# Last chunk of an up-projection given the wide operand of its neighbours, with a bank wait moved to the last combination

## The chip, the cores and the metric

The kernel runs on one core of a Trainium2 chip. The metric is the device time of one execution in microseconds. A core has TensorE (matmuls and weight loads), VectorE, ScalarE, GpSimd and SyncE, which run their own instruction streams and wait for each other through semaphores; transfers run on 16 DMA engines.

## The reference

One decoder layer over 512 tokens, width 2048. Attention groups come first. The part that matters here is the feed-forward half:

```python
def conv_glu_ffn(h, w_up, conv_w, conv_b, w_down):
    u = h @ w_up                          # 512 x 2048 by 2048 x 11264
    c = depthwise causal conv, width 3, over tokens, + conv_b
    gate, val = jnp.split(c, 2, axis=-1)
    return (jax.nn.gelu(gate, approximate=True) * val) @ w_down   # 5632 x 2048
```

## The kernel before

The up-projection is computed in 22 chunks (CHUNKS), each of 256 gate and 256 value columns. A chunk takes h and its weights as 2 by 2 blocks and forms seven block products in place of eight (P1 to P7, with the Strassen-Winograd sums S1 to S4 of h and T1 to T4 of the weights). Every product comes in two halves f of 128 columns, so a chunk has 14 steps s = 2p + f, in the order P1, P2, P6, P5, P7, P3, P4. Each step runs over 8 k. The product with float32 accuracy is made from high and low parts: high by high, high by low and low by high.

There are two forms of a step. Chunks in PAIRED use `two`: the high and low parts of h lie side by side, so one matmul of the high weights runs over 512 columns (high and low of h), and a second one of the low weights over 256. The bank then holds two 256-column halves which have to be added. The other chunks use `three_more`: three matmuls over 256 columns, and the bank holds the sum already.

The seven products are combined by VectorE out of PSUM banks: c11, c22, c21, and, in the paired form only, c12 (L2061), which adds the second half of bank x onto what ScalarE copied (L1444). In the paired form c11, c22 and c21 are operations over 512 columns, each followed by a fold that adds the two halves (L2034); in the other form they are single operations over 256 columns (L2017, L2023, L2027). ScalarE takes snapshots of bank x between the products that share it (snap_paired L1441 over 512 columns, snap L1462 over 256).

VectorE's order is written out by hand in after(w), which runs once for each step, behind a wait for hp_used, the count of finished steps. It has, in this order: sums for the down-projection (sums_a, L1927), the low half of the weights of the step four ahead (hp_to_lo, L1906 or L1903), the convolution taps of the chunk before (L2068, L2071), its product and the sums of its left operand, then the combinations, then the low halves of left operands (item_to_lo, L1912). c11 stands at step 5 of a paired chunk and at step 10 of another:

```python
if s == (5 if c in PAIRED else 10) and c > 0:
    for half in range(2):
        (c11_paired if c in PAIRED else c11)(c, half)
if c in PAIRED and s in (11, 12):
    c12(c, s - 11)
```

c22 follows at steps 8 and 9, c21 at steps 12 and 13. ScalarE's after(w) makes the high halves four steps ahead, takes the snapshots and begins the convolution of the chunk that ends, once the combinations are there.

Behind chunk 21 the down-projection begins without a pause. Its step d has two half-products, e = 2d (products p3 and p7) and e = 2d + 1 (p1 and p5), each product for m = 0 and 1 with three matmuls over 512 columns. Its banks are those of the up-projection under other names: p1 writes the banks that held x (ring 0 and 1), and p5 the ones of c21 (side 2 and 3). bank_free says what the first product in each bank waits for. VectorE makes the low halves for the down-projection, the sums of its weight blocks, and the taps of chunk 21, in the same list.

SyncE issues the weight loads, each behind the split that frees its buffer; GpSimd issues three accumulating transfers for each chunk from chunk 3 on, that make T1, T3 and T4.

Of the kernel before, what the change touches and what calls it, by code (L numbers as in the profile page):

```python
# [73 lines left out]
CHUNKS = FT // 2  # L74
N_PROD = 7
HPS = 2 * N_PROD
PAIRED = range(3, CHUNKS - 1)
H_DOWN = CHUNKS * HPS
N_PAIRS = FT // 2
N_PASS = 4  # L80
# [29 lines left out]
def snap_count(c, i, f):  # L110

    return SNAPS.index((c, i, f)) + 1 if (c, i, f) in SNAPS else 8 * c + 2 * i + f + 1
# [79 lines left out]
def keep_count(n, what, m):  # L192
    return KEEPS.index((n, what, m)) + 1


def sum_count(n, what, m):
    return SUMS.index((n, what, m)) + 1
# [221 lines left out]
def build(nc, x, mem, rel_bias, w_in, a_sinks, w_mem_kv, w_out, g_mix_post, w_up, w_down, g_ffn_post,  # L419
# [13 lines left out]
    with ExitStack() as ctx:  # L433
# [9 lines left out]
        def sem(name):  # L443
            return ctx.enter_context(nc.semaphore(name))
# [140 lines left out]
        t4_in, c12_done, c11_folded = sem("t4_in"), sem("c12_done"), sem("c11_folded")  # L585
        c21_folded, c22_folded = sem("c21_folded"), sem("c22_folded")
        c11_kept = sem("c11_kept")
        snap_done, c11_done, c22_done, c21_done = sem("snap_done"), sem("c11_done"), sem("c22_done"), sem("c21_done")
# [63 lines left out]
        def bank_width(c):  # L652
            return S if c in PAIRED else HALF_S

        def folds(c, f):

            return 2 * (c - PAIRED[0]) + f + 1

# [23 lines left out]
        def t_count(c, name):  # L682

            if c < PAIRED[0]:
                order = ("T1", "T3", "T2", "T4") if c == 0 else ("T1", "T2", "T3", "T4")
                return 4 * c + order.index(name) + 1
            return 4 * PAIRED[0] + c - PAIRED[0] + 1

        def t_ready(c, name):

            if c >= PAIRED[0] and name != "T2":
                return {"T1": t1_in, "T3": t3_in, "T4": t4_in}[name], 16 * (c - PAIRED[0] + 1)
            return t_done, t_count(c, name)
# [1573 lines left out]
        def _(pe):  # L2267
# [313 lines left out]
            def bank_free(v, name, m):  # L2581

                if v == 0:
                    {"p3": lambda: pe.wait_ge(snap_done, snap_count(1, 3, m)),
                     "p7": lambda: pe.wait_ge(c11_done, 2 * (CHUNKS - 1) + m + 1),
                     "p1": lambda: pe.wait_ge(snap_done, snap_count(CHUNKS - 1, 3, m)),
                     "p5": lambda: pe.wait_ge(c21_done, 2 * (CHUNKS - 1) + m + 1)}[name]()
                else:
                    kept = {(1, "p3"): (0, "12"), (1, "p7"): (0, "21"), (1, "p1"): (0, "11"),
                            (2, "p6"): (1, "12"), (2, "p2"): (1, "21"), (2, "p4"): (1, "11")}.get((v, name))  # L2590
                    last = {(1, "p5"): (0, "22a"), (3, "p6"): (1, "22a"), (3, "p2"): (0, "11"),
                            (3, "p4"): (0, "21b")}.get((v, name))
                    if kept:
                        pe.wait_ge(f_kept, keep_count(*kept, m))
                    if last:
                        pe.wait_ge(f_summed, sum_count(*last, m))
# [5 lines left out]
            def down_product(d, name, m):  # L2602

                v, p = pass_pair(d)
                j = d % N_PAIRS
                if j == 0:
                    bank_free(v, name, m)
                half, at = {"p3": (0, 0), "p7": (0, 1), "p1": (1, 0), "p5": (1, 1),
                            "p6": (0, 1), "p2": (0, 0), "p4": (1, 0)}[name]
                op = {"p1": 0, "p3": 1, "p7": 2, "p5": 3, "p6": 0, "p2": 1, "p4": 2}[name]  # L2610
                hi, lo = left_op("AB"[v // 2], p, op, m)
                w_hi_, w_lo_ = [x[:, at * BLK:(at + 1) * BLK] for x in half_at(HALF_ORDER.index((d, half)))]
                return three(bank_of(v, name, m)[:, :], hi, lo, w_hi_, w_lo_, j == 0, j == N_PAIRS - 1)
# [56 lines left out]
```

## Time and profile before

| what | value |
|---|---|
| median of 3 runs | 2002.81 us (2002.68 to 2005.13) |
| profiled execution, its own time | 2000.05 us |
| its span, first to last instruction | 1998.1 us |
| mean granted TensorE clock | 0.998 |
| TensorE busy | 1966.3 us, 98% |
| VectorE busy | 1475.0 us, 74% |
| ScalarE busy | 1012.6 us, 51% |
| chunk 21, TensorE's first to last step | 1517.47 to 1557.79 us |
| start of the down-projection | 1557.79 us |

Times are microseconds from the start of the span. A busy TensorE is not one at its peak, since the ends of pipelined matmuls are modelled and overlap; the distance between starts is what a matmul costs in a stream. The same holds for VectorE: its operations are shown with a tail that overlaps the next one's start, so costs are taken from start to start.

### The profile page before, as it was taken

The numbers are of one execution on the slowest core, as the hardware profiler recorded it, in microseconds if no ns is written. First come the engines' busy times: TensorE is split into PE (matmuls) and PEld (weight loads), VectorE is DVE, ScalarE is ACT, GpSimd is POOL, SyncE is SP. The second block draws the span as 40 slices with busy tenths as digits, with TensorE's granted clock in tenths as the row PEclk, the third lists the DMA queues.
The fourth block names the chain that finished last, engine by engine and source line by source line (L and its number), as shares of the span: only waits on it lengthen the run. The fifth ranks groups of instructions, "written<-read, shape, count | busy, mean of one in ns | idle before, by whom it ended". The sixth has DMA issues, their size and how long they took to land.

```text
span 1998.1 us, 27810 instructions
## 1 busy us (share of the span) xinstructions
PE 1966.3 (98%) x10408; PEld 1678.4 (84%) x10408; DVE 1475.0 (74%) x2044; ACT 1012.6 (51%) x1539; POOL 55.1 (3%) x65
## 2 busy tenths in 40 slices
PE   8999999999999999999999999999999999999998
PEld 6888888888887889888888888888889887888786
DVE  4343544445436899788888888888888998889888
ACT  6442323435435764555555555555555655555454
POOL 0000000000000000000000000000000000000000
PEclk9999999999999999999999999999999999999999
DMA  9462322221646534777877787887786997877675
GB/s 383 147 223 94 102 90 64 85 64 64 241 133 200 185 121 162 195 194 209 230 198 198 216 228 192 205 227 210 200 207 193 310 323 233 276 244 242 214 265 202
DMA packets 229108, 388.02 MB, mean 194 GB/s; under 512 B 11842, under 2 KB 139970, under 8 KB 219120
## 3 DMA queue, kind: packets, MB, share of 16 engines
q1 hardware_dynamic: 219520, 320.19, 47.8%
q0 software_dynamic: 8208, 59.77, 14.9%
q10 hardware_dynamic: 1248, 6.29, 0.8%
q8 instruction: 83, 1.36, 0.3%
q14 instruction: 49, 0.40, 0.1%
HBM read 286.30 MB, written 44.07 MB: 165 GB/s over the span
## 4 chain that ended last, share of the span: by engine, by line
PE 85%; DVE 9%; issue 2%; ACT 2%; DMA 0%; DVEq 0%; ACTq 0%
PE ring L2514 15%; PE ring L2270 13%; PE ring L2272 12%; PE ring L2271 12%; PE ring L2516 8%; PE side L2514 7%; PE side L2516 3%; DVE w_lo L1906 3%; PE side L2270 3%; PE side L2271 2%; PE side L2272 2%; PE side L2346 1%; PE side L2319 1%; DVE f L2116 1%; PE side L2329 1%
## 5 line engine op out<-in xcount | busy, mean ns | idle before, releaser
L1605 DVE TENSOR_TENSOR w_lo<-raw,w_hi 128x512 fp32r<-128x512 f32 x256 | 169.5, 688 | 270.5 <-ACT w_hi L1122 270.3
L2514 PE MATMUL ring<-s,w_hi 128*128 128x512 f32 x864 | 306.2, 397 | 2.3 <-ACT snaps L1441 2.2
L1906 DVE TENSOR_TENSOR w_lo<-raw,w_hi 128x1024 fp32r<-128x1024 f32 x216 | 253.3, 1173 | 74.4 <-ACT w_hi L1332 55.9
L1906 DVE TENSOR_TENSOR w_lo<-q,w_hi 128x1024 fp32r<-128x1024 f32 x218 | 255.4, 1172 | 44.0 <-ACT w_hi L1332 27.1
L1122 ACT ACTIVATE w_hi<-raw 128x512 fp32r<-128x512 f32 x256 | 151.1, 622 | 198.2 <-PE ring L2272 193.8
L2516 PE MATMUL ring<-s,w_lo 128*128 128x256 f32 x864 | 242.0, 280 | 0.0
L1332 ACT ACTIVATE w_hi<-q 128x1024 fp32r<-128x1024 f32 x176 | 185.1, 1055 | 51.6 <-PE side L2516 46.0
L2514 PE MATMUL ring<-a,w_hi 128*128 128x512 f32 x576 | 202.6, 396 | 0.0
L2270 PE MATMUL ring<-w_hi,act_hi 128*128 128x512 f32 x488 | 193.0, 395 | 9.2 <-DVE w_lo L1605 8.7
L2514 PEld LDWEIGHTS ring<-s,w_hi 128*128 128x128 f32 x864 | 162.0, 188 | 44.3 <-ACT snaps L1441 6.2
L1332 ACT ACTIVATE w_hi<-raw 128x1024 fp32r<-128x1024 f32 x130 | 135.1, 1056 | 112.4 <-DVE raw L1609 78.4
L2272 PE MATMUL ring<-w_hi,act_lo 128*128 128x512 f32 x488 | 190.8, 391 | 0.0
L2271 PE MATMUL ring<-w_lo,act_hi 128*128 128x512 f32 x488 | 190.7, 391 | 0.0
L2516 PEld LDWEIGHTS ring<-s,w_lo 128*128 128x128 f32 x864 | 163.2, 189 | 0.0
L2516 PE MATMUL ring<-a,w_lo 128*128 128x256 f32 x576 | 161.4, 280 | 0.0
L2270 PE MATMUL ring<-act_hi,w_hi 128*128 128x512 f32 x384 | 155.2, 404 | 0.0
L2272 PE MATMUL ring<-act_hi,w_lo 128*128 128x512 f32 x384 | 150.2, 391 | 0.0
L2271 PE MATMUL ring<-act_lo,w_hi 128*128 128x512 f32 x384 | 149.5, 389 | 0.0
L1343 ACT ACTIVATE w_hi<-q 128x1024 fp32r<-128x1024 f32 x86 | 82.6, 960 | 99.8 <-PE ring L2272 47.8
L1343 ACT ACTIVATE w_hi<-raw 128x1024 fp32r<-128x1024 f32 x86 | 82.5, 960 | 94.7 <-PE ring L2272 49.3
L2514 PEld LDWEIGHTS ring<-a,w_hi 128*128 128x128 f32 x576 | 108.0, 188 | 25.6
L2270 PEld LDWEIGHTS ring<-w_hi,act_hi 128*128 128x128 f32 x488 | 92.2, 189 | 29.5 <-issue 8.5
(331 smaller groups left out, 4360.0 us busy)
## 6 DMA issues: line engine op xcount, KB each, us to landing
q<-in_w_up SPq DMA_DIRECT2D x65, 1024.0 KB, 5.4
raw<-in_w_in SPq DMA_DIRECT2D x24, 1024.0 KB, 5.2
raw<-in_w_up SPq DMA_DIRECT2D x23, 1024.0 KB, 8.3
q<-q POOLq DMA_DIRECT2D x19, 1024.0 KB, 6.9
q<-raw POOLq DMA_DIRECT2D x19, 1024.0 KB, 6.9
raw<-q POOLq DMA_DIRECT2D x19, 1024.0 KB, 7.3
q<-in_w_down SPq DMA_DIRECT2D x66, 256.0 KB, 4.7
raw<-in_w_down SPq DMA_DIRECT2D x66, 256.0 KB, 4.4
```

Of the source, the lines that this page charges most:

```text
L1122: act.activation(w_hi[:, s, r * QTR:(r + 1) * QTR], raw[:, s, r * QTR:(r + 1) * QTR], ACT.Copy).then_inc(hi_done, 1)
L1332: act.activation(hp_hi[:, h % 4, :].rearrange("p (k n) -> p k n", n=P), hp_source(h), ACT.Copy, scale=-1.0 if p == P1 else 1.0).then_inc(h ...
L1343: act.activation(half_at(e)[0], half_source(e), ACT.Copy).then_inc(hp_hi_done, 1)
L1605: dve.tensor_tensor(w_lo[:, s, q], raw[:, s, q], w_hi[:, s, q].bitcast(F32), ALU.subtract).then_inc(lo_done, 1)
L1906: dve.tensor_tensor(lo, src, hi.bitcast(F32), ALU.subtract).then_inc(hp_lo_done, 1)
L2116: dve.tensor_tensor(dst, a, b, op).then_inc(f_summed, 1)
L2270: pe.matmul(dst, a_hi_, b_hi_, start=first, stop=False)
L2271: pe.matmul(dst, a_hi_, b_lo_, start=False, stop=False)
L2272: return pe.matmul(dst, a_lo_, b_hi_, start=False, stop=last)
L2319: pe.matmul(score_ps[score_bank(n)][:, 0:nk * P], q_place(n), keys[:, k0 * P:(k0 + nk) * P], start=True, stop=True).then_inc(scores_ready, 1)
L2514: pe.matmul(bank.rearrange("p (h n) -> p h n", h=2), b_hi, hi_lo, start=first, stop=False, skip_group_check=True)
L2516: return pe.matmul(bank[:, 0:HALF_S], b_lo, hi_lo[:, 0, :], start=False, stop=last, skip_group_check=True)
```

## The change

PAIRED is widened by one, so that chunk 21, the last of the up-projection, takes the paired form. With it come the wide snapshots, the folds, c12 for this chunk, c11 at step 5 in place of step 10, and conv starts that wait for the folds. The down-projection's p1 writes the banks from which c12 of chunk 21 now reads, so it waits for c12 and no longer for ScalarE's copy alone.

```diff
-PAIRED = range(3, CHUNKS - 1)
+PAIRED = range(3, CHUNKS)
...
                 if v == 0:
                     {"p3": lambda: pe.wait_ge(snap_done, snap_count(1, 3, m)),
                      "p7": lambda: pe.wait_ge(c11_done, 2 * (CHUNKS - 1) + m + 1),
-                     "p1": lambda: pe.wait_ge(snap_done, snap_count(CHUNKS - 1, 3, m)),
+                     "p1": lambda: pe.wait_ge(c12_done, folds(CHUNKS - 1, m)),
                      "p5": lambda: pe.wait_ge(c21_done, 2 * (CHUNKS - 1) + m + 1)}[name]()
```

## Rows read from the trace of the kernel before

**Rows 1.** The page, part 1: busy time and share of the span

```profile
PE 1966.3 (98%) x10408; PEld 1678.4 (84%) x10408; DVE 1475.0 (74%) x2044; ACT 1012.6 (51%) x1539; POOL 55.1 (3%) x65
```

**Rows 2.** Windows: chunks 19, 20 and 21, and the start of the down-projection

```profile
core 0: us, PE busy (x) PEld busy (x) DVE busy (x) ACT busy (x) POOL busy (x), PEclk, DMA share, GB/s
1438.84:1477.96 39.12, 39.09 (x227) 33.94 (x226) 33.76 (x44) 21.72 (x28) 2.58 (x3) 1.00 0.79 212
1477.96:1517.47 39.51, 39.51 (x226) 34.16 (x225) 33.87 (x44) 21.72 (x28) 2.62 (x3) 1.00 0.76 203
1517.47:1557.79 40.32, 40.32 (x338) 40.32 (x337) 34.67 (x42) 23.54 (x31) 1.74 (x2) 1.00 0.77 218
...
1557.79:1601.00 43.21, 43.21 (x193) 35.64 (x192) 42.20 (x43) 25.99 (x29) 0.00 (x0) 1.00 0.87 290
```

**Rows 3.** Timeline of TensorE: start us, us, engine, line, operation

```profile
1511.82 0.40 PE L2514 MATMUL side<-a,w_hi 128*128 128x512 f32 x1
...
1517.47 0.28 PE L2520 MATMUL ring<-a,w_hi 128*128 128x256 f32 x1
...
1523.24 0.28 PE L2520 MATMUL ring<-a,w_hi 128*128 128x256 f32 x1
...
1561.22 0.39 PE L2270 MATMUL ring<-w_hi,act_hi 128*128 128x512 f32 x1
...
1562.58 0.39 PE L2270 MATMUL side<-w_hi,act_hi 128*128 128x512 f32 x1
```

**Rows 4.** Timeline of VectorE, chunk 20 (paired)

```profile
1489.44 0.74 DVE L2068 SCALAR_TENSOR_TENSOR c_gate<-u_gate,conv,c_gate 128x511 f32<-128x511 f32 x1
...
1510.93 0.68 DVE L2046 TENSOR_TENSOR snaps<-snaps,side 128x512 f32<-128x512 f32 x1
...
1511.99 1.22 DVE L1903 SCALAR_TENSOR_TENSOR w_lo<-q,w_hi 128x1024 fp32r<-128x1024 f32 x1
...
1517.21 0.42 DVE L2061 TENSOR_TENSOR u_val<-ring,u_val 128x256 f32<-128x256 f32 x1
1517.54 0.68 DVE L2053 TENSOR_TENSOR snaps<-side,snaps 128x512 f32<-128x512 f32 x1
```

**Rows 5.** Timeline of VectorE, chunk 21 and behind it

```profile
1528.66 0.74 DVE L2068 SCALAR_TENSOR_TENSOR c_gate<-u_gate,conv,c_gate 128x511 f32<-128x511 f32 x1
...
1546.47 1.22 DVE L1927 TENSOR_TENSOR q<-q 128x1024 f32<-128x1024 f32 x1
...
1550.79 1.23 DVE L1906 TENSOR_TENSOR w_lo<-q,w_hi 128x1024 fp32r<-128x1024 f32 x1 [1.61 <-ACT w_hi L1343]
1551.93 0.75 DVE L2017 TENSOR_TENSOR u_gate<-ring,snaps 128x256 f32<-128x256 f32 x2
...
1557.13 1.22 DVE L1906 TENSOR_TENSOR w_lo<-q,w_hi 128x1024 fp32r<-128x1024 f32 x1
1558.27 0.42 DVE L2027 TENSOR_TENSOR u_gate<-side,snaps 128x256 f32<-128x256 f32 x1
...
1562.01 0.42 DVE L2027 TENSOR_TENSOR u_gate<-side,snaps 128x256 f32<-128x256 f32 x1
```

**Rows 6.** Timeline of ScalarE: the first snapshot's second half, chunks 20 and 21

```profile
1486.68 0.58 ACT L1441 ACTIVATE snaps<-ring 128x512 f32<-128x512 f32 x1
...
1526.10 0.36 ACT L1462 ACTIVATE snaps<-ring 128x256 f32<-128x256 f32 x1
```

**Rows 7.** Waits of TensorE and of its weight loads, 1399 to 1620 us

```profile
PE ring L2270 <- DVE w_lo L1906: 0.3, 1, 0.3
...
PEld side L2270 <- DVE u_gate L2027: 0.2, 1, 0.2
```

**Rows 8.** The chain that ended last, in order of time: start us, us, what

```profile
1563.47 0.82 DVE w_lo L1906
...
1610.04 0.50 PE ring L2270
```

**Rows 9.** Waits of VectorE, 1650 to 1700 us

```profile
DVE w_lo L1906 <- ACT w_hi L1343: 7.5, 7, 1.6
```

## The prediction

> **What bounds the kernel now.** I read the page first, for the shares: TensorE is busy 98% of the span and VectorE 74% [rows 1]. That says only that TensorE sets the pace almost everywhere; it doesn't say how near VectorE is to setting it in the stretch that is edited. So I then read the busy time by stretch, with one window for each chunk: the last chunks with the shared wide operand take 39.12 and 39.51 us, the last chunk of all, without it, 40.32 us, and TensorE is busy in all of each. Behind them, in the first 43 us of the down-projection, VectorE is busy for 42.20 of 43.21 us [rows 2]. The reader is to see two bounds side by side: TensorE up to 1557.79, and from there a VectorE that has no room. The waits of the stretch say who gave way: TensorE waits once for a low half (0.3 us) and its weight load once for VectorE's last combination (0.2 us) [rows 7]. These are small, but they are touches: nothing that VectorE does between them can come later without TensorE feeling it. The chain of waits confirms it: from 1563.47 to 1610.04 it runs over VectorE and ScalarE and not over TensorE [rows 8]. The timelines of both engines then give the prices.
>
> **TensorE's part of the change.** A step over k in the wide form is a matmul over 512 columns and one over 256; in the narrow form it is three over 256. Columns are the same, 768. Sixteen wide steps take 1517.47 - 1511.82 = 5.65 us, sixteen narrow ones 1523.24 - 1517.47 = 5.77 us [rows 3]: 0.353 against 0.361 us. A chunk has 14 x 8 = 112 steps, so 39.5 against 40.4 us; the windows say 39.51 against 40.32. The change takes 0.8 us off TensorE's chunk, and the down-projection could begin at 1557.0 in place of 1557.79. This counts the short wait for a snapshot which the wide chunks have.
>
> In the Trainium skill, "TensorE: Matmul & The Clock Gate", section "Back-to-back issue gap", the gap between matmuls is the columns at 2.4 GHz and about 2.5 ns for each matmul. By it three matmuls become two, and 112 x 2.5 ns = 0.28 us is an estimate of the whole gain, because the columns stay: a rule that speaks against this change. The rows show more for each step than the page gives (353 and 361 ns against 325 and 328) and a larger difference, and I go by the rows.
>
> **VectorE's part, up to the tenth step.** Each combination of the wide form works on 512 columns and is followed by a fold of 256, and the combination of bank x (c12, L2061) is new. It is also moved: c11 goes from step 10 to step 5. In chunk 20, from the first tap at 1489.44 to the split behind the second c22 at 1511.99, VectorE needs 22.55 us [rows 4]. In chunk 21 the same way goes from 1528.66 to 1550.79, 22.13 us, and this holds 1.61 us of idleness at its end and one operation more, the down-projection's first sum at 1546.47, 1.14 us [rows 5]. So the wide chunk 21 needs 22.55 + 1.14 = 23.69 us. Its first tap comes a little later, because ScalarE's snapshot in front is wider (0.58 against 0.36 us) [rows 6]: 1528.66 + 0.22 + 23.69 = 1552.57 in place of 1550.79. The 1.61 us of idleness are used up, and 1.8 us are left over. The split at step 10 for the first half of the down-projection is the work that is late.
>
> **VectorE's part, from there to the last combination.** Before, VectorE goes from 1550.79 to 1563.47, 12.68 us, without idling [rows 5, 8]. An operation over 256 columns takes 0.33 us from start to start (the c12 from 1517.21 to 1517.54), and a combination over 512 with its fold 1.06 us (the second c22, 1510.93 to 1511.99) [rows 4]. Out go the two narrow c11 (the x2 at 1551.93 [rows 5]), 0.66 us. In come two c12, 0.66 us. Each of two c21 grows from 0.33 to 1.06 us, 0.73 more. Sum: 12.68 - 0.66 + 0.66 + 1.46 = 14.14 us, and 1552.57 + 14.14 = 1566.71. VectorE is then **3.2 us** behind where it was.
>
> ScalarE also gets work. Four copies grow by 0.22 us, 0.9 us in all, beside matmuls, since ScalarE waits for TensorE at most steps. Its conv starts now wait for the folds, which puts its split of half-product 4 and the last conv start behind VectorE's c21; at each point I find ScalarE done 0.4 us or more before VectorE wants the result, so I take nothing for it. If that cover is gone, 0.4 to 1 us are added, which is in the range. SyncE's queue issues the same transfers, each let go by a VectorE split or a spill, in the same order; it moves with VectorE. GpSimd's queue has the same three accumulating transfers for this chunk, which hang on splits ahead of the change.
>
> **The wait that is changed.** p1 of the down-projection now waits for c12. Before, its second matmul group begins at 1561.22, 3.43 us behind the down-projection's start [rows 3]; in the new time it would be 1557.0 + 3.43 = 1560.4. The second c12 stands behind the split that began at 1557.13 [rows 5], so it begins at 1552.57 + (1557.13 + 1.14 - 1550.79) - 0.66 + 0.33 = 1559.72 and is done at 1560.14. The wait costs nothing, by 0.3 us. Queued behind it in TensorE's order is all of the down-projection; a miss here would be swallowed by the next wait anyhow.
>
> **The wait that is late next.** p5's second group waits for the second c21 and begins at 1562.58 before, in step with VectorE, which delivers at 1562.43 [rows 3, 5]. After, TensorE would want it at 1557.0 + 4.79 = 1561.8. VectorE begins it at 1552.57 + (1562.01 - 1550.79) + 0.73 = 1564.52 and ends the 512 columns (0.68 us, as in chunk 20 [rows 4]) at 1565.2. TensorE waits 3.4 us, of which 0.8 are what it had gained: it is 2.6 us later than before.
>
> **Further on.** VectorE has no idle time until it hands over the low half at 1610.0, for which TensorE already waits 0.3 us [rows 7, 8]. VectorE arrives 3.2 us later there. TensorE would be 2.6 us late and waits for the rest, and the two meet with 3.2 us of delay, which contains the 2.6 and isn't added to it. Later in the first pass VectorE waits for ScalarE again (7.5 us in 7 waits between 1650 and 1700) [rows 9], so its debt ends, but TensorE is the bound and nothing gives its time back. The sum is +3.2 us: 2003.3 us against this execution's own 2000.05 (a span of 1998.1 and 1.95 around it). The median of the runs is 2002.81, 2.8 above the profiled execution, and I put the change on that: **2006.0 us**, 0.16% more.
>
> **Rivals.**
> - *The gain stays* (the other side). VectorE's added work would find its room between steps 5 and 10, or in leads that TensorE leaves. For it: 1.61 us of idleness in front of 1550.79 [rows 5], and splits of the down-projection that are ready ahead of need. It decides where VectorE's delay at 1562 is under zero, against my +3.2. Against it: the same stretch of chunk 20 has no such idleness [rows 4]. Price: -0.8 us, 2002.0. By the page's gap it would be -0.3 us, 2002.5.
> - *Part of the debt is absorbed.* If the tenth step is not late (the 1.8 us are found), the c21 growth of 1.46 us alone remains: 2004.3.
> - *The waits add up.* The stall of 3.4 us at p5 would hold back VectorE as well, since its steps wait for a used half-product, and the debt of 3.2 us would come on top of 2.6: +5.8 us, 2008.6. It decides where VectorE, at about 1568, would have to wait for the half that TensorE ends 0.7 us behind 1565.2. By my sum it comes there 2 us later than that, so it doesn't wait.
>
> **How the numbers follow.** A measurement of this kernel can tell about 0.2%, 4.0 us, from no change (the three runs lie within 2.5 us). The forecast has 0.65, the kept gain 0.12, the partial debt 0.10, the sum of waits 0.13. The forecast's own range is 2004.5 to 2007.5, from ScalarE's cover (+1) and VectorE's arrival in chunks of 39.1 to 39.7 us (half a microsecond each way) and the scatter of runs. Slower by over 0.2%: nearly all of the sum of waits (0.12) and 0.14 of the forecast, whose centre is 0.8 us from the bound; 0.26. Faster by over 0.2% needs scatter on top of the kept gain: 0.03. Within: 0.71. The range takes in the kept gain and leaves out the sum of waits: 2001.8 to 2008.2.
>
> **What would show it.** In the profile after: chunk 21 at 39.5 us; VectorE without idleness at step 10, its split there near 1552.6; c21's second combination ending at about 1565.2; a TensorE wait of about 3.4 us on it near 1562; a second wait of 0.5 to 1 us near 1612; no wait on c12; the end 3.2 us later. Wrong would be: TensorE going through 1562 without a wait; a wait on L2061; or a second wait as large as the first.

## The result and the profile after

The changed kernel's median is 2007.80 us (12 runs) against 2003.41 us (12 runs of the kernel before): a ratio of 1.0019, 95% interval 1.0012 to 1.0027, so 2.4 to 5.4 us slower; the medians are 4.4 us apart. The forecast was 2006.0 us, 3.2 above a median of 2002.81. The measured median lies inside the stated range (2001.8 to 2008.2) and 0.3 us above the forecast's own part of it (2004.5 to 2007.5). Among the experiments below, one run of the kernel before took 2427 us at a mean granted clock of 0.753; it is left out of every comparison.

The profiled execution has a span of 2005.9 us against 1998.1 us, 7.8 us more, and this can't be read as it stands: half of it lies ahead of the change. Chunk 21 begins at 1521.24 in place of 1517.47, while the instruction streams are the same up to there. I therefore count from the first matmul of chunk 21 to a fixed one: the 481st of the down-projection, called the mark below (480 matmuls after its first, and ahead of the first wait that belongs to the next pass).

Windows of the changed kernel: chunk 21, and 43 us behind it. They answer [rows 2].

```profile
core 0: us, PE busy (x) PEld busy (x) DVE busy (x) ACT busy (x) POOL busy (x), PEclk, DMA share, GB/s
1521.24:1560.82 39.58, 39.58 (x226) 34.34 (x225) 35.25 (x44) 22.70 (x29) 1.74 (x2) 1.00 0.73 198
1560.82:1604.00 43.18, 39.89 (x170) 32.59 (x169) 41.92 (x45) 25.11 (x28) 0.00 (x0) 0.96 0.86 282
```

The chunk is down from 40.32 to 39.58 us. Behind it TensorE is no longer busy all the time (39.89 of 43.18 us), and the mean granted clock is 0.96.

Timeline of TensorE in the changed kernel, from the first matmul of chunk 21 over the start of the down-projection to the second group of p5, and the mark. It answers [rows 3].

```profile
1521.24 0.40 PE L2514 MATMUL ring<-a,w_hi 128*128 128x512 f32 x1
...
1560.82 0.40 PE L2270 MATMUL side<-w_hi,act_hi 128*128 128x512 f32 x1
...
1565.37 0.39 PE L2272 MATMUL side<-w_hi,act_hi 128*128 128x512 f32 x1
1569.04 0.80 PE L2270 MATMUL side<-w_hi,act_hi 128*128 128x512 f32 x1 [3.29 <-DVE junk L2053]
1569.63 0.63 PE L2271 MATMUL side<-w_lo,act_hi 128*128 128x512 f32 x1
...
1572.56 0.40 PE L2272 MATMUL side<-w_hi,act_hi 128*128 128x512 f32 x1
1572.80 0.39 PE L2270 MATMUL ring<-w_hi,act_hi 128*128 128x512 f32 x1
...
1674.82 0.39 PE L2270 MATMUL side<-w_hi,act_lo 128*128 128x512 f32 x1
```

The kernel before has the mark at 1667.29:

```profile
1667.29 0.39 PE L2270 MATMUL side<-w_hi,act_lo 128*128 128x512 f32 x1
```

So 1667.29 - 1517.47 = 149.82 us before, and 1674.82 - 1521.24 = 153.58 us after: **3.76 us more**. Nothing comes back behind the mark: the last four matmuls of all begin at 1988.02 before and at 1995.55 after, and 1995.55 - 1521.24 - (1988.02 - 1517.47) = 3.76 us again.

```profile
1988.02 1.88 PE L2642 MATMUL ring<-f,tokens 128*128 128x512 f32 x4
...
1995.55 1.88 PE L2642 MATMUL ring<-f,tokens 128*128 128x512 f32 x4
```

VectorE in the changed kernel, from the first tap of chunk 21 to the fourth half-product's split. It answers [rows 5].

```profile
1532.67 0.74 DVE L2068 SCALAR_TENSOR_TENSOR c_gate<-u_gate,conv,c_gate 128x511 f32<-128x511 f32 x1
...
1553.03 1.22 DVE L1927 TENSOR_TENSOR q<-q 128x1024 f32<-128x1024 f32 x1
...
1556.36 1.22 DVE L1906 TENSOR_TENSOR w_lo<-q,w_hi 128x1024 fp32r<-128x1024 f32 x1
...
1563.50 0.42 DVE L2061 TENSOR_TENSOR u_val<-ring,u_val 128x256 f32<-128x256 f32 x1
1563.84 0.68 DVE L2053 TENSOR_TENSOR snaps<-side,snaps 128x512 f32<-128x512 f32 x1
...
1567.17 1.22 DVE L1906 TENSOR_TENSOR w_lo<-q,w_hi 128x1024 fp32r<-128x1024 f32 x1
1568.30 0.68 DVE L2053 TENSOR_TENSOR junk<-side,junk 128x512 f32<-128x512 f32 x1
...
1570.50 1.22 DVE L1906 TENSOR_TENSOR w_lo<-raw,w_hi 128x1024 fp32r<-128x1024 f32 x1
```

The reader is to see two distances. From the first tap to the split of step 10: 1556.36 - 1532.67 = 23.69 us; the idleness of 1.61 us ahead of step 10 is gone (0.68 us of idleness are left at 1545.89, and chunk 20 has the same 0.68 at 1502.66, so they are in the sum that was carried over). From there to the split of half-product 4: 1570.50 - 1556.36 = 14.14 us. The second c21 ends at 1568.98, and TensorE's matmul follows it at 1569.04. I call the time by which VectorE runs late against the kernel before its debt; at this split it is (1570.50 - 1521.24) - (1563.47 - 1517.47) = 3.26 us.

The waits of TensorE from 1560 to 1700 us in the changed kernel, which answer [rows 7]:

```profile
PE side L2270 <- DVE junk L2053: 3.3, 1, 3.3
PE side L2270 <- DVE f L2116: 1.4, 2, 1.0
```

No wait for c12 (L2061), and none for a low half. The second line, which lies behind the mark, is in the kernel before too.

### The profile page after: what moved, and what is told of

Same layout as the page of the kernel before. It is cut to its first block, busy times and chain, and to the rows that moved or that the text cites. A ratio compares the mean times of both kernels' runs of the same rounds, so it can differ in the third digit from the quotient of the medians.

```text
span 2005.9 us, 27596 instructions
## 1 busy us (share of the span) xinstructions
PE 1969.6 (98%) x10296; PEld 1674.5 (83%) x10296; DVE 1479.9 (74%) x2052; ACT 1014.4 (51%) x1539; POOL 55.2 (3%) x65
## 4 chain that ended last, share of the span: by engine, by line
PE 86%; DVE 9%; issue 3%; ACT 2%; DMA 0%; DVEq 0%; ACTq 0%
PE ring L2514 15%; PE ring L2270 13%; PE ring L2272 13%; PE ring L2271 13%; PE ring L2516 8%; PE side L2514 7%; PE side L2516 4%; PE side L2270 3%; PE side L2271 3%; PE side L2272 3%; DVE w_lo L1906 3%; PE side L2346 1%; PE side L2319 1%; DVE f L2116 1%; ACT w_hi L1332 1%
## 5 line engine op out<-in xcount | busy, mean ns | idle before, releaser
L2514 PE MATMUL ring<-s,w_hi 128*128 128x512 f32 x912 | 324.1, 398 | 3.7 <-ACT snaps L1441 3.5
L2516 PE MATMUL ring<-s,w_lo 128*128 128x256 f32 x912 | 255.8, 280 | 0.0
L2514 PE MATMUL ring<-a,w_hi 128*128 128x512 f32 x608 | 214.6, 397 | 0.0
L2514 PEld LDWEIGHTS ring<-s,w_hi 128*128 128x128 f32 x912 | 171.2, 188 | 48.2 <-ACT snaps L1441 7.2
L2516 PEld LDWEIGHTS ring<-s,w_lo 128*128 128x128 f32 x912 | 172.2, 189 | 0.0
L2516 PE MATMUL ring<-a,w_lo 128*128 128x256 f32 x608 | 170.5, 280 | 0.0
L2514 PEld LDWEIGHTS ring<-a,w_hi 128*128 128x128 f32 x608 | 114.1, 188 | 27.6
```

What stands on the lines that cost most here:

```text
L2514: pe.matmul(bank.rearrange("p (h n) -> p h n", h=2), b_hi, hi_lo, start=first, stop=False, skip_group_check=True)
L2516: return pe.matmul(bank[:, 0:HALF_S], b_lo, hi_lo[:, 0, :], start=False, stop=last, skip_group_check=True)
```

## The experiments

All distances run from chunk 21's first matmul. "Second p5" is the start of the group that waits for the second c21. The expectations name the 240th matmul of the down-projection and the table the 481st; the delays at the two agree within 0.01 us, except with the debt spread, where it is -0.21 us at the 240th.

| kernel | chunk 21 | second p5 | mark | against before |
|---|---|---|---|---|
| before | 40.32 | 45.11 | 149.82 | |
| changed | 39.58 | 47.80 | 153.58 | +3.76 |
| changed, again | 39.57 | 47.85 | 154.90 | +5.08 |
| wide matmuls alone | 39.57 | 44.41 | 149.25 | -0.57 |
| debt alone | 40.31 | 47.68 | 152.52 | +2.70 |
| c21 at the head | 39.59 | 45.50 | 153.10 | +3.28 |
| c12 late | 39.57 | 47.76 | 153.05 | +3.23 |
| longer wait | 39.57 | 49.81 | 155.56 | +5.74 |
| debt spread | 39.57 | 44.40 | 149.80 | -0.02 |
| lows first, wide | 39.57 | 44.35 | 148.51 | -1.31 |
| lows first, wide, again | 39.57 | 44.35 | 148.52 | -1.30 |
| lows first, narrow | 40.32 | 45.10 | 149.14 | -0.68 |

**1. Wide matmuls alone.** The two forms of the change are taken apart: the matmuls, without what they cost VectorE.

```diff
 def bank_width(c):
-    return S if c in PAIRED else HALF_S
+    return S if c >= PAIRED[0] else HALF_S
...
-                    if c in PAIRED:
+                    if c >= PAIRED[0]:
                         mm = two(bank, ...)
```

and c11, c22, c21 and the snapshots of chunk 21 read columns 0 to 255 of their banks, so this kernel leaves a part of the result out.

> Chunk 21 gets the wide matmuls (112 pairs in place of 336 single ones), but VectorE and ScalarE keep the narrow operations over the first 256 columns of each bank, c11 stays at step 10 and there is no c12; the product with the low part of h is so left out of chunk 21's result. Theory (the loss is VectorE's debt): chunk 21 lasts 39.5 us, no wait at c21 beyond some tenths, and the kernel is faster than before by what TensorE saves, 0.7 to 0.8 us, less what a wait for the low half near 1610 takes back (VectorE is the bound there, so most of the 0.8 us may be given back: 0 to 0.8 us faster). Rival (the wide form itself costs, in the bank or in the weight loads): slower by 3 us or more even so.

Measured: 2002.01 us (11 runs), ratio 0.9995 (0.9986 to 1.0004). The chunk is 39.57 us, the gain of TensorE 0.75 us. The profile's wait near 1610 is there still:

```profile
PE side L2270 <- DVE f L2116: 1.4, 2, 0.9
PE ring L2270 <- DVE w_lo L1906: 0.4, 1, 0.4
```

At the mark 0.57 us are left. So the wide matmuls by themselves don't make the kernel slower; what does is elsewhere.

**2. Debt alone.** The kernel before, with dead work on VectorE.

```diff
+                    if c == CHUNKS - 1:
+                        extra({8: 2, 9: 3, 12: 1, 13: 1}.get(s, 0))   # additions over 128x512
                     if s in (8, 9):
```

> The kernel before, with narrow matmuls, and seven dead additions over 512 columns on VectorE in chunk 21: two at step 8, three at step 9, one at step 12, one at step 13. They use up the 1.6 us of idleness ahead of step 10 and leave VectorE about 3.2 us late at the last c21. Theory: TensorE waits about 3.1 us for the second c21; the granted clock falls for the first nine or so matmuls behind the wait, as in the changed kernel, 1.7 us; in all 4.2 us slower than before up to the 240th matmul of the down-projection, the 0.8 us more than the changed kernel's 3.8 being the gain that this kernel lacks, less some tenths. Rival (debt without a clock cost): 3.2 us. Rival (wide matmuls are at fault): no change.

Measured: 2007.88 us (7 runs), ratio 1.0024 (1.0013 to 1.0036), so 2.6 to 7.2 us slower with narrow matmuls: VectorE's debt alone makes a loss. Two terms of the expectation missed. The second p5 is 2.57 us late and not 3.1, so the seven additions made a smaller debt than I had meant. And the granted clock did not fall in the profiled execution. TensorE's timeline:

```profile
1567.08 0.39 PE L2284 MATMUL side<-w_hi,act_hi 128*128 128x512 f32 x1
1569.89 0.50 PE L2282 MATMUL side<-w_hi,act_hi 128*128 128x512 f32 x1 [2.42 <-DVE u_gate L2027]
1570.23 0.39 PE L2283 MATMUL side<-w_lo,act_hi 128*128 128x512 f32 x1
1570.46 0.40 PE L2284 MATMUL side<-w_hi,act_hi 128*128 128x512 f32 x1
```

The matmuls behind the wait of 2.42 us start 0.23 us apart, where in the changed kernel, behind 3.29 us, they start 0.43 us apart. The mark is 2.70 us late, which is the debt and nothing more: the rival without a clock cost holds for this execution. The ratio's 4.8 us are more than this profile's 2.7, and the two agree only through the interval's lower part (2.6 us). Other runs of this kernel probably paid for the clock, as the end of the next section says.

**3. c21 at the head.** The wait is shortened, the debt kept.

```diff
                 dve.wait_ge(hp_used, w + 1)
+                if w == H_DOWN - 1:
+                    c21_paired(c, 1)
...
-                    if s in (12, 13):
+                    if s in (12, 13) and w != H_DOWN - 1:
```

> The changed kernel, with the second c21 (and its fold) put at the head of VectorE's list at step 13, ahead of the sum and the low half. It is ready 2.3 us earlier, so TensorE's wait there falls from 3.3 to about 1.0 us. The debt itself, 3.3 us, is unchanged. Theory: the granted clock doesn't fall behind a wait of 1 us; TensorE meets VectorE's debt later, in several waits for low halves of 0.5 to 1 us at half-products 9 to 19, which sum to about 3.3 us of delay at the 240th matmul in place of 3.8. Rival (the one wait was the whole cost and VectorE has leads to give): 0.4 us over before, or 3.4 less than the changed kernel.

Measured: 2006.50 us (11 runs), ratio 1.0018 (1.0009 to 1.0027). The waits of TensorE up to 1680 us:

```profile
PE ring L2272 <- DVE w_lo L1906: 1.8, 4, 0.5
PE side L2272 <- DVE junk L2053: 1.0, 1, 1.0
```

The wait at c21 fell from 3.3 to 1.0 us, the granted clock stayed at 1.00. Of the four waits for low halves three are new, at 1584.80, 1591.02 and 1597.25; the one at 1614.25 is that of the kernel before at 1610.04. The mark is +3.28 us. The debt is paid in another place, and the rival (one wait was the whole cost) is out.

**4. Debt spread.** Work that is needed late is moved past the stretch in which VectorE is the bound.

```diff
 def conv_at(w, c, s):
...
-        return (w - H_DOWN) // 2 if w % 2 == 0 else None
+        return {0: 0, 4: 1, 8: 2, 12: 3, 16: 4, 20: 6, 24: 7}.get(w - H_DOWN)
...
-                if w == H_DOWN + 15:
+                if w == H_DOWN + 25:
                     spill(CHUNKS - 1)
```

with c21 at the head, and the left operand's low half of step 12 behind it.

> The changed kernel, with the second c21 at the head of step 13, the left operand's low half of step 12 behind it, and the convolution of chunk 21 spread out: its four pairs of taps at half-products 4, 8, 12 and 16 in place of 2, 4, 6 and 8, its product at 20 in place of 12, its sums at 24 in place of 14. Theory (VectorE is the bound from 1551 to 1610, TensorE elsewhere): with 5 us of VectorE's work moved past half-product 13, TensorE keeps the 0.8 us and loses no 0.6 us wait near 1610: 0.7 to 1.4 us faster than before at the 240th matmul, 5 us faster than the changed kernel. Rival (the debt only shifts and is paid later in the first pass): slower than before by 1 us or more.

Measured: 2002.76 us (11 runs), ratio 1.0003 (0.9994 to 1.0012); -0.02 us at the mark where 0.7 to 1.4 were expected. The 3.8 us were undone, but not turned into a gain. The waits of the weight loads, 1559 to 1680 us, show what is left:

```profile
PEld ring L2274 <- DVE w_lo L1906: 1.9, 6, 0.6
PEld side L2274 <- DVE junk L2053: 0.2, 1, 0.2
```

Six short waits for low halves. In VectorE's list the low half for such a half-product stands behind the low half of a left operand, which is needed later than it; experiment 6 tests whether this is the reason.

**5. Longer wait.** The changed kernel with `extra(3)` ahead of the second c21, for the price of the clock.

> The changed kernel, with three dead additions over 512 columns on VectorE (some 0.65 us each) ahead of the second c21. TensorE's wait grows from 3.3 to about 5.3 us. Theory (the fall of the granted clock is one price for each long wait, paid once): the nine matmuls behind it again run at half the clock and cost 1.7 us more than at full clock; 2.0 us more than the changed kernel at the 240th matmul. Rival (the price grows with the wait): more than 2.5 us at half the clock. Rival (the low clock was chance): the matmuls behind the wait start 0.23 us apart.

Measured: 2010.65 us (5 runs), ratio 1.0031 (1.0019 to 1.0043). TensorE's timeline:

```profile
1572.20 0.76 PE L2282 MATMUL side<-w_hi,act_hi 128*128 128x512 f32 x1 [5.29 <-DVE junk L2053]
1572.75 0.63 PE L2283 MATMUL side<-w_lo,act_hi 128*128 128x512 f32 x1
...
1575.95 0.39 PE L2282 MATMUL ring<-w_hi,act_hi 128*128 128x512 f32 x1
```

The wait is 5.29 us, 2.00 more. Nine matmuls take 1575.95 - 1572.20 = 3.75 us, as in the changed kernel (1572.80 - 1569.04 = 3.76), where nine at full clock take 9 x 0.227 = 2.04: 1.7 us both times. The mark is 1.98 us later than in the changed kernel. In these two profiles the price didn't grow with the wait. The runs are 3.8 to 8.6 us slower than before.

**6. Lows first, wide.** As the fourth experiment, and the left operands' low halves one step later in VectorE's list.

```diff
-                for i in ITEMS_AT.get(w, []):
-                    item_to_lo(i)
+                late = range(H_DOWN - 2, H_DOWN + 2 * N_PAIRS - 8)
+                for at in ([] if w in late else [w]) + ([w - 1] if w - 1 in late else []):
+                    for i in ITEMS_AT.get(at, []):
+                        item_to_lo(i)
```

> The changed kernel with c21 at the head of step 13 and the convolution spread as in the run before, and in addition the left operands' low halves put one half-product later on VectorE, behind the sum and the weights' low half, for which TensorE waits first. Theory (the run before lost about 1 us in small waits for odd half-products, whose low half stood behind a left operand needed only later): these waits vanish, and TensorE keeps 0.74 us of its chunk and the 0.6 us wait near 1610: 1.0 to 1.3 us faster than before at the 240th matmul, and 0.0 to 0.1% faster in the runs. Rival (VectorE simply has too much work up to 1610, whatever the order): as the run before, 0.2 us of gain or less.

Measured: 2002.01 us against 2003.44 us, ratio 0.9992 (0.9983 to 1.0001), and -1.31 us at the mark. TensorE's waits from chunk 21's start to 1690 us are down to the one line that every kernel here has, behind the mark:

```profile
PE side L2274 <- DVE f L2116: 1.4, 2, 1.0
```

**7. Lows first, narrow.** The same order in the kernel before, with chunk 21 narrow.

> The kernel before (chunk 21 narrow), with the same spread convolution and the same late left operands. Theory: only the wait near 1610 goes, so 0.6 us faster than before at the 240th matmul, and the wide chunk's 0.7 us is what the run above has beyond this one. Rival (the new order gives more than the wide chunk does): 1 us or more.

Measured: 2002.97 us, ratio 0.9997 (0.9988 to 1.0006), -0.68 us at the mark. The wide chunk has 0.63 us more than this, so by the profiles the change does deliver its TensorE gain once VectorE's list makes room for it. The other 0.68 us of the 1.31 come from the order and not from the change.

**8. c12 late.** The second c12 behind the first c21, for the price of the wait that the change rewrites.

```diff
-                    if c in PAIRED and s in (11, 12):
+                    if c in PAIRED and s in (11, 12) and not (c == CHUNKS - 1 and s == 12):
                         c12(c, s - 11)
...
                         (c21_paired if c in PAIRED else c21)(c, s - 12)
+                    if c == CHUNKS - 1 and s == 12:
+                        c12(c, 1)
```

> The changed kernel, with the second c12 put behind the first c21 at step 12, so that it comes 1.06 us later. Theory (the new wait has 0.2 to 0.3 us of room, and what it misses is swallowed by the wait for the second c21): TensorE waits about 0.8 us for c12 at its second p1 and as much less at c21, and stands where the changed kernel stands at the 240th matmul (within 0.1 us); the granted clock may stay up, as the wait is cut in two, and then it is 0.5 us ahead. Rival (the bank wait has a price of its own): 0.8 us later.

Measured in one run only, the profiled one (2005.95 us): TensorE's waits up to 1680 us are

```profile
PE side L2272 <- DVE junk L2053: 2.3, 1, 2.3
PE ring L2272 <- DVE u_val L2061: 0.6, 1, 0.6
PE ring L2272 <- DVE w_lo L1906: 0.5, 2, 0.4
```

The wait was cut in two, 0.6 and 2.3 us, the matmuls behind start 0.23 us apart, and the mark is at +3.23 us: 0.53 us ahead of the changed kernel, as expected. TensorE reaches the second p5 at 47.76 us, where the changed kernel does (47.80), so the bank wait has no price of its own here. The 0.53 us belong to the clock, which stayed up behind the broken wait; with one execution it isn't shown that it always would.

**9. Both again.** The version of experiment 6, and the changed kernel, once more on one chip.

> The version with the wide chunk, c21 at the head of step 13, the spread convolution and the late left operands, once more, to narrow its interval. Theory: 1.3 us ahead of before at the 480th matmul of the down-projection, counted from chunk 21's start, and a ratio of 0.9993 to 0.9994 over both sets of runs. Rival: the first profile's 1.3 us were chance, under 0.5 us now.

> The changed kernel as it is, profiled once more. Theory: the same wait of 3.3 us for the second c21, the granted clock at half for nine matmuls behind it, and 3.8 us behind the kernel before at the 480th matmul, counted from chunk 21's start; the other 3.8 us by which the first profile's chunk 21 began later are not the change's and will differ. Rival (the start of chunk 21 is late because of the change): again 3 us or more later than 1517.5.

Measured: 2001.15 us against 2002.59 us, ratio 0.9995 (0.9986 to 1.0004), -1.30 us at the mark, for the first; neither interval leaves out no change, so in the runs the gain isn't shown, and it rests on the two profiles. For the second: 2007.39 us, ratio 1.0020 (1.0012 to 1.0029). Its wait is 3.30 us again, but the two other terms of the expectation missed. The clock's price isn't 1.7 us again:

```profile
1567.74 0.79 PE L2270 MATMUL side<-w_hi,act_hi 128*128 128x512 f32 x1 [3.30 <-DVE junk L2053]
...
1573.46 0.58 PE L2271 MATMUL ring<-w_lo,act_hi 128*128 128x512 f32 x1
1573.87 0.39 PE L2272 MATMUL ring<-w_hi,act_hi 128*128 128x512 f32 x1
```

Fourteen matmuls are slow, 1573.87 - 1567.74 = 6.13 us where 3.18 would do: 2.95 us. The mark is at +5.08, not +3.8. Chunk 21 begins at 1519.89 here, 2.4 us later than in the profile before. Over all twelve profiles, whose instructions up to there are the same, it begins between 1517.47 and 1522.39, and the kernel before happens to have the earliest; the versions with a narrow chunk 21 begin it at 1522.21 and 1520.79. So the first profile's 3.77 us ahead of the change are such scatter.

## Why the prediction was right, and what it left out

- TensorE's chunk: 39.5 us and 0.8 us of gain predicted, 39.58 and 0.74 measured. The page's gap would have made it 0.28 us ("TensorE: Matmul & The Clock Gate" of the Trainium skill, "Back-to-back issue gap"; the section gives it for a single matmul by itself and says that a stream with weight loads differs, which the prediction leaves out). The runs side with the rows.
- VectorE up to step 10: 23.69 us predicted, 23.69 measured. From there: 14.14 us and 14.14 us. Built from start-to-start distances in the neighbour chunk, the sums came out to the hundredth.
- The wait for c12: none, and experiment 8 shows that a miss is swallowed by the next wait.
- The wait for the second c21: 3.4 us predicted, 3.29 measured, and TensorE 2.69 us late there (2.6 predicted).
- Further on: the text put TensorE 2.6 us late and let VectorE's debt of 3.2 us set the end by a second wait near 1612. There was none. **The step that failed is the one that let TensorE go on at full clock behind the wait.** Nine matmuls at half the clock made it 1.7 us later still, so that it came behind VectorE's debt: 2.69 + 1.7 = 4.4 us, less the 0.6 us which the kernel before loses near 1610 (by matmul starts; its wait row says 0.3) and this one does not, is the 3.8 us measured. That the total still came near 3.2 us is in part luck: the clock added 1.7 us that the sum didn't have, but it moved the mark only from about +3.25 (experiments 3 and 8, without it) to +3.76, since some 1.2 us of it fell into time that TensorE would have waited anyhow. Where the clock stayed up (experiments 3 and 8), the mark is at +3.28 and +3.23 us: the predicted sum, with later waits for low halves as predicted, if not at the place named.
- The rival of the kept gain fell with experiments 2 and 3, that of the partly absorbed debt with the 23.69 us, which make the tenth step late. The rival of the added waits had its size nearer than its mechanism: in the changed kernel's second profile the delay is 5.1 us, but by the clock and not by a wait of VectorE for TensorE.
- ScalarE's cover held except for 0.47 us at 1575, where VectorE waited for a high half that ScalarE could begin only behind a late half-product. TensorE did not feel it.

The prices of 1.7, 1.7 and 2.95 us behind waits of 3.29, 5.29 and 3.30 us follow from how long the lower clock was granted. These are the windows at a granted clock of 0.50 in the changed kernel, with the longer wait, and in the changed kernel again:

```profile
core 0: us, PE busy (x) PEld busy (x) DVE busy (x) ACT busy (x) POOL busy (x), PEclk, DMA share, GB/s
1569.06:1572.46 3.40, 3.40 (x8) 2.72 (x9) 3.40 (x4) 2.71 (x3) 0.00 (x0) 0.50 0.67 219
...
1572.27:1575.67 3.40, 3.40 (x8) 2.69 (x9) 3.40 (x4) 2.71 (x3) 0.00 (x0) 0.50 0.69 212
...
1567.04:1573.85 6.81, 6.11 (x14) 4.79 (x15) 6.75 (x8) 2.79 (x4) 0.00 (x0) 0.50 0.88 252
```

Half of the time in which TensorE works there is lost: 1.7, 1.7 and 3.06 us. In the third, the first 0.7 us of the lower clock fell into the wait and cost nothing. Why the lower clock was granted twice as long in that execution stays open.

How often the runs without a profile pay is seen in part, since each has its mean granted clock on record; 3.4 us at half the clock take 0.0009 off it. Of the 23 runs of the changed kernel 15 are at 0.997, and of the 7 with the debt alone 3. The 71 runs of the kernel before that are listed with the experiments are all at 0.998 or above, and so are the 22 of "lows first, wide". So the debt alone probably paid in some of its runs though not in its profile. The digits are too coarse to say more.

## What to carry to other kernels

Before a change that saves TensorE some tenths and hands VectorE small extra operations, look at the stretch behind it: an engine that is 74% busy over the span had no idle microsecond for sixty, and its debt of 3.3 us was paid in full, whether in one wait or in several, until work was moved out of the stretch. Sum such a stretch start to start from a neighbour that already has the form, and count as delay what lies beyond the last idle gap. The remedy is the order of the list: work for which TensorE waits next goes ahead of work that is due later; here that turned 3.8 us of loss into 1.3 us of gain in the profiles, 0.7 of which the new order gives without the change; the runs alone don't show a gain.

## What the runs showed of the hardware

A single wait of TensorE in a busy stream had a price beyond itself. Behind waits of 0.99, 2.3 and 2.42 us the next matmuls over 512 columns started 0.23 us apart; behind 3.29, 3.30 and 5.29 us they started 0.43 us apart, with the granted clock at 0.50, which is the lower of its two levels (1.2 GHz against 2.4), for nine to fourteen matmuls. The window in the changed kernel, and the one behind the wait of 2.42 us of the debt alone (columns as above):

```profile
1569.10:1571.10 2.00, 2.00 (x5) 1.61 (x6) 2.00 (x3) 1.62 (x2) 0.00 (x0) 0.50 0.53 139
...
1569.89:1573.89 4.00, 4.00 (x18) 3.31 (x19) 4.00 (x4) 2.70 (x3) 0.00 (x0) 1.00 1.03 314
```

These are six executions; no wait between 2.42 and 3.29 us was measured.

"TensorE: Matmul & The Clock Gate" of the Trainium skill, section "HAM oscillation — how this bites in real kernels", says that a long enough wait of TensorE lets the chip throttle it and the work behind starts cold; these traces agree, with 1.7 to 2.95 us for each. Two short waits cost less than one long one that left TensorE at the same place: in experiment 8, with 0.6 and 2.3 us, TensorE began the second p5 at 47.76 us and the mark is at +3.23, in the changed kernel, with 3.29 us and the slow matmuls, at 47.80 and +3.76.
